# Last tile of a conv, pooling and MLP layer: squares summed on TensorE, table load, MLP start and output norm rearranged

## The diff under test

Four things, all in the last tile (`LAST` = 3). For the norms n2 and n3 of the last tile GpSimd adds six squares, and the last square goes to TensorE as a second matmul into the same bank. ScalarE runs a Ln on one column ahead of the n2 norm's Ln. The first three F1 groups run together: for each chunk k, one matmul of each group. In the output norm VectorE multiplies each chunk by `final_g` as it becomes ready, into `cf`; ScalarE writes the reciprocal root twice, first into SBUF (`tqc[0]`) and then into PSUM; VectorE multiplies chunks 0 to 4 from PSUM, GpSimd chunks 5 to 7 from SBUF, and the stores are issued in the order 0, 1, 5, 2, 3, 6, 4, 7.

```diff
+NPY = 3
+DIRECT = (("n2", LAST), ("n3", LAST))
+ADDS = {nt: 7 * i - sum(d in NORMS[:i] for d in DIRECT) for i, nt in enumerate(NORMS)}
...
 def norm_mean(kind, t):                                  # TensorE
-                q.wait_ge("pool_acc", 7 * n)
-                pe.matmul(psum[b][:, 0:NT], lhsT=oned[:, :], rhs=accN[:, :], start=True, stop=True).then_inc(s["pe_norm"], 1)
+                last = (kind, t) in DIRECT
+                q.wait_ge("pool_acc", ADDS[kind, t] + (6 if last else 7))
+                m = pe.matmul(psum[b][:, 0:NT], lhsT=oned[:, :], rhs=accN[:, :], start=True, stop=not last)
+                if last:
+                    q.wait_ge("act_sq", 8 * n)
+                    m = pe.matmul(psum[b][:, 0:NT], lhsT=oned[:, :], rhs=tq[ADDS[kind, t] % 2][:, :], start=False, stop=True)
+                m.then_inc(s["pe_norm"], 1)
...
 def stage_F(t):                                          # TensorE
+                    together = 3 if t == LAST and jb == 0 else 0
+                    if together:
+                        b3 = [take(("F1", t, jj)) for jj in range(together)]
+                        for k in range(NCH):
+                            q.wait_ge("act_s2", 8 * t + k + 1)
+                            for jj in range(together):
+                                m = pe.matmul(psum[b3[jj]][:, 0:NT], lhsT=wcol(slot, k, jj), rhs=s_t[:, k, :], start=k == 0, stop=k == 7)
+                                if k == 7:
+                                    m.then_inc(s["pe_F1"], 1)
...
 def stage_F(t):                                          # VectorE
+                    if t == LAST:
+                        q.wait_ge("dve_x2", 8 * t + j + 1)
+                        dve.tensor_scalar(out=cf[:, j, :], in0=xch(t, j), scalar1=vecs[:, FG, j:j + 1], scalar2=None, op0=ALU.mult).then_inc(s["dve_yg"], 1)
...
-            norm_apply("n3", LAST, 0, 8)                     # VectorE
+            q.wait_ge("act_rs", NORMN["n3", LAST])
+            q.wait_ge("dve_yg", 8)
+            for j in range(NCH - NPY):
+                dve.tensor_tensor(out=cf[:, j, :], in0=cf[:, j, :], in1=psum[bank_at["norm", "n3", LAST]][:, 0:NT], op=ALU.mult).then_inc(s["dve_y"], 1)
...
+            act.activation(out=sls[:, 0:1], in_=epst[:, 0:1], func=AF.Ln).then_inc(s["act_ln"], 1)
             norm_rs("n2", LAST)                              # ScalarE
...
-            norm_rs("n3", LAST)
+            q.wait_ge("pe_norm", NORMN["n3", LAST])
+            pn = psum[bank_at["norm", "n3", LAST]][:, 0:NT]
+            step(act.activation(out=pn, in_=pn, func=AF.Ln, bias=epst[:, 0:1], scale=1.0))
+            act.activation(out=tqc[0][:, :], in_=pn, func=AF.Exp, scale=-0.5).then_inc(s["act_rsl"], 1)
+            act.activation(out=pn, in_=pn, func=AF.Exp, scale=-0.5).then_inc(s["act_rs"], 1)
...
 def norm_add(kind, t, j):                                # GpSimd
+                if j == 7 and (kind, t) in DIRECT:
+                    return
...
+            q.wait_ge("act_rsl", 1)                          # GpSimd, after stage_F(LAST)
+            q.wait_ge("dve_yg", 8)
+            for j in range(NCH - NPY, NCH):
+                pool.tensor_tensor(out=cf[:, j, :], in0=cf[:, j, :], in1=tqc[0][:, :], op=ALU.mult).then_inc(s["pool_y"], 1)
...
-            for j in range(NCH):                             # SyncE
-                y_out(LAST, j, j + 1)
+            order = sorted(range(NCH), key=lambda j: j if j < NCH - NPY else 2 * (j - NCH + NPY) + 1.5)
+            for j in order:
+                if j < NCH - NPY:
+                    q.wait_ge("dve_y", 8 * LAST + j + 1)
+                else:
+                    q.wait_ge("pool_y", j - NCH + NPY + 1)
+                sp.dma_start(out=yo[LAST][:, j * NT:(j + 1) * NT], in_=cf[:, j, :]).then_inc(s[f"out_y{LAST % 2}"], 16)
```

More of the change, by code:

```diff
@@ L53 @@
 pe_snorm pe_sln pe_conv pe_sconv pe_smp pe_merge
-act_step act_scT act_sq act_h act_rs act_ssq act_srs act_pmS act_sig act_ssig act_rep act_cf act_csq act_u act_su act_gate act_sgate
+act_step act_scT act_sq act_h act_rs act_rsl act_ln act_ssq act_srs act_pmS act_sig act_ssig act_rep act_cf act_csq act_u act_su act_gate act_sgate
 act_s2 act_lsq act_lrs act_silu act_slsq act_slrs act_ssilu act_r2 act_r2s act_merge
 dve_step dve_const dve_cfx dve_hodd dve_tn dve_shs dve_mod dve_a dve_atail dve_sa dve_saes dve_rep dve_cf dve_scf
-dve_pool dve_su dve_spool dve_po dve_co dve_msum dve_spo dve_spls dve_x1 dve_x2 dve_sres dve_y dve_sy
+dve_pool dve_su dve_spool dve_po dve_co dve_msum dve_spo dve_spls dve_x1 dve_x2 dve_sres dve_y dve_yg dve_sy
 dve_lvar dve_lsub dve_lmul dve_slvar dve_sln dve_merge
-pool_step pool_mask pool_acc pool_wq pool_cacc pool_ctail pool_chain pool_spool pool_msum
+pool_step pool_mask pool_acc pool_wq pool_cacc pool_ctail pool_chain pool_spool pool_y pool_msum
 in_c in_bT in_xs in_cwr in_vec in_psc in_pm in_u in_x0 in_x1 in_sh0 in_sh1 in_sh2 in_sh3
@@ L604, in stage_F @@
                         sp = take(("smp", "F1", jb // 2), hold=True)
+                    together = 3 if t == LAST and jb == 0 else 0
[7 more added lines that the diff above has]
+                                    m.then_inc(s["pe_F1"], 1)
                     for jj in range(4):
                         j = jb * 4 + jj
-                        b = take(("F1", t, j))
-                        for k in range(NCH):
+                        b = bank_at["F1", t, j] if jj < together else take(("F1", t, j))
+                        for k in range(0 if jj < together else NCH):
                             q.wait_ge("act_s2", 8 * t + k + 1)
                             m = pe.matmul(psum[b][:, 0:NT], lhsT=wcol(slot, k, jj), rhs=s_t[:, k, :], start=k == 0, stop=k == 7)
-                        m.then_inc(s["pe_F1"], 1)
+                        if jj >= together:
+                            m.then_inc(s["pe_F1"], 1)
                         block_free[bi] = ("pe_F1", 32 * t + j + 1)
@@ L749, in tensor_program @@
             stage_F(LAST)
-            give(norm_mean("n3", LAST), "dve_y", 8 * LAST + 8)
+            give(norm_mean("n3", LAST), "dve_y", 8 * LAST + 8 - NPY)
             assert bl.n == len(PLAN)
@@ L1184, in norm_sq @@
                 else:
-                    i = 7 * (m - 1) + j - 1
+                    i = ADDS[kind, t] + j - 1
                     q.wait_ge("pool_acc", i - 1)
```

## The computation

```python
def _rms(x):
    xf = x.astype(jnp.float32)
    return xf * lax.rsqrt(jnp.mean(xf * xf, axis=-1, keepdims=True) + EPS)

def _layer(x, c, ...):                       # x: (N, T, 1024)
    h = (_rms(x) * (1.0 + sc1) + sh1).astype(dt)
    z = h @ w_in                             # five projections
    ...                                      # GLU + conv + layer norm, pooling, gates
    m = jax.nn.sigmoid(ga) * o_a + jax.nn.sigmoid(gb) * o_b
    x = x + (g1 * (m @ w_out)).astype(dt)
    h2 = (_rms(x) * (1.0 + sc2) + sh2).astype(dt)
    f = jnp.square(jax.nn.relu(h2 @ w_ff1)) @ w_ff2
    x = x + (g2 * f).astype(dt)

y_prompt = (_rms(xp) * final_g).astype(dt)
```

## The kernel as it stood

| what | before |
| --- | --- |
| median of 3 runs | 1147.29 us (1145.31 to 1149.48) |
| the profiled execution, its time | 1139.94 us |
| its span on the slowest core | 1138.4 us |
| spans of the 8 cores | 1129.1 to 1138.4 us |
| TensorE busy | 1037.2 us, 91% of the span |
| chain of waits: TensorE, DMA | 78%, 12% of the span |
| in F1 and F2 at full clock, 49 matmuls | 10.74 us |
| last O matmul, first F1 matmul | ended 996.98 us, started 1005.90 us |
| last F2 matmul | ended 1122.15 us |

### Profiler output for the unedited kernel

One profiled execution on the slowest core, in us unless ns is written; L12 is line 12 of the kernel. 1 busy time (PEld: TensorE's weight loads), 2 busy tenths in 40 slices (PEclk: granted clock), 3 DMA queues, 4 the chain that ended last, 5 costly groups with the idle time before them and its releaser, 6 DMA issues.

```text
span 1138.4 us, 18815 instructions; the slowest of 8 cores (1129.1 to 1138.4 us)
## 1 busy us (share of the span) xinstructions
PE 1037.2 (91%) x6814; PEld 492.5 (43%) x6936; DVE 478.9 (42%) x770; ACT 484.0 (43%) x808; POOL 428.2 (38%) x385
## 2 busy tenths in 40 slices
PE   0597678999999999999999999999999999969994
PEld 0453434544555554444444444444444444424442
DVE  0677444458921225156941323358802242420012
ACT  2265236255556224336456234264564152166310
POOL 6427741631552237342453245630541170410011
PEclk9999889999999999999999999999999999979997
DMA  9999999999799999997677899748967554424412
GB/s 179 189 170 180 181 184 217 225 203 167 128 166 165 179 217 220 251 241 187 142 159 166 195 219 318 210 143 185 231 155 217 189 199 173 148 74 148 148 74 74
DMA packets 40633, 205.36 MB, mean 180 GB/s; under 512 B 4016, under 2 KB 4400, under 8 KB 26544
## 3 DMA queue, kind: packets, MB, share of 16 engines
q0 software_dynamic: 20304, 77.01, 44.9%
q1 hardware_dynamic: 20240, 127.15, 33.3%
HBM read 238.24 MB, written 45.34 MB: 249 GB/s over the span
## 4 chain that ended last, share of the span: by engine, by line
PE 78%; DMA 12%; issue 3%; DVE 2%; POOL 2%; ACT 2%; SPq 0%; POOLq 0%; DVEq 0%; ACTq 0%
PE ps L610 20%; PE ps L632 19%; DMA ring<-wblk 5%; PE ps L519 5%; PE ps L469 5%; PE ps L464 5%; PE ps L567 4%; PE ps L588 4%; PE ps L394 4%; PE ps L544 3%; PE ps L499 3%; DMA wscr<-ring 3%; PE ps L450 1%; DMA xT<-xin 1%; DMA ring<-wscr 1%
## 5 line engine op out<-in xcount | busy, mean ns | idle before, releaser
L610 PE MATMUL ps<-s_t,ring 128*128 128x512 bf16 x987 | 230.6, 383 | 8.6 <-ACT s_t L1208 4.6
L632 PE MATMUL ps<-r2f,ring 128*128 128x512 bf16 x998 | 220.5, 379 | 1.4
L1538 POOL TENSOR_TENSOR accN<-accN,tqn 128x512 f32<-128x512 f32 x84 | 107.2, 1276 | 263.7 <-ACT tqn L1187 260.4
L610 PEld LDWEIGHTS ps<-s_t,ring 128*128 128x128 bf16 x1024 | 97.3, 98 | 131.0 <-issue 23.8
L632 PEld LDWEIGHTS ps<-r2f,ring 128*128 128x128 bf16 x1024 | 99.7, 98 | 118.9
L1514 POOL DMA_DIRECT2D ring<-wblk x72 | 52.9, 736 | 260.8 <-PE ps L469 68.1
L1187 ACT ACTIVATE tqn<-xT 128x512 f32<-128x512 f32 x84 | 52.3, 627 | 195.8 <-DVE xT L1039 151.5
L1039 DVE SCALAR_TENSOR_TENSOR xT<-ps,modT,xT 128x512 f32<-128x512 f32 x32 | 24.0, 750 | 236.6 <-PE ps L632 236.6
L519 PE MATMUL ps<-h,ring 128*128 128x512 bf16 x498 | 114.1, 382 | 8.5 <-DMA ring<-wblk 7.6
L1368 ACT ACTIVATE ps<-ps 128x512 f32<-128x512 f32 x128 | 74.5, 582 | 109.7 <-PE ps L610 109.7
L874 DVE COPY pooled<-aext 32x1040 bf16<-32x1040 bf16 x120 | 85.7, 714 | 1.7
(11 more groups left out here) (145 smaller groups left out, 1236.5 us busy)
## 6 DMA issues: line engine op xcount, KB each, us to landing
ring<-wblk POOLq DMA_DIRECT2D x72, 1024.0 KB, 17.5
ring<-wscr SPq DMA_DIRECT2D x68, 1024.0 KB, 6.7
wscr<-ring SPq DMA_DIRECT2D x32, 1024.0 KB, 11.6
xT<-xin SPq DMA_DIRECT2D x8, 1024.0 KB, 10.6
yo<-xT SPq DMA_DIRECT2D x12, 512.0 KB, 7.1
yo<-xT SPq DMA_DIRECT2D x8, 256.0 KB, 3.2
ncs_old<-sconv SPq DMA_DIRECT2D x1, 1664.0 KB, 20.3
xT<-shist POOLq DMA_DIRECT2D x4, 352.0 KB, 35.3
```

The lines of the kernel that those rows point to most:

```text
L610: m = pe.matmul(psum[b][:, 0:NT], lhsT=wcol(slot, k, jj), rhs=s_t[:, k, :], start=k == 0, stop=k == 7)
L632: m = pe.matmul(psum[b][:, 0:NT], lhsT=slot[:, k * 128:(k + 1) * 128], rhs=r2f[:, k * 512:(k + 1) * 512], start=k == 0, stop=k == 31)
L1538: pool.tensor_tensor(out=accN[:, :], in0=accN[:, :], in1=tq[i % 2][:, :], op=ALU.add).then_inc(s["pool_acc"], 1)
```

## A guess before measuring

TensorE was taken to bound the kernel (91% busy), waiting for a short chain around the second norm and after the last MLP group. Gains 2.0 + 3.1 + 2.4 - 0.2 = 7.3 us gave 1140.0 us, range 1136.0 to 1144.5.

## Timing with the edit

The kernel now needs 0.64% less time.

The changed kernel took 1137.61 us (median of 11 runs) where the kernel before took 1146.21 us beside it: ratio 0.9936, 95% interval 0.9915 to 0.9957, which is 7.3 us of 1146.21 (4.9 to 9.7). In some executions of either kernel the cores of one die show a lower granted clock and the time is longer (one of 1292.4 us here); the ratios and intervals leave these out. A later comparison gave 0.9967 (0.9939 to 0.9996). The changed kernel is faster in both; how much, the time of the slowest core tells only to within some microseconds.

The account below looks back on a forecast made before the run.

Parts of the forecast that it names:

- The wait: Second norm before the last MLP: fewer matmuls for the mean and the table load run meanwhile, gain 2.0 us.
- The MLP start: First three F1 groups of the last MLP: run chunk by chunk instead of about 10.9 us, gain 3.1 us (2.3 to 3.9).
- 24 matmuls cost 0.43 us each until the clock rises: First three F1 groups in the last tile: 0.22 us each after the rise, 7 to 8.6 us in all.
- The last norm: Norm after the last MLP: sums' matmul runs early, the other ends near 1125.0 instead of 1127.4 us, gain 2.4 us.
- The output: Final multiplies and stores: VectorE starts 0.65 us later, its work is split, compute does not limit stores; loss 0.2 us.
- GpSimd's multiplies take twice their time beside VectorE: Output: three multiplies at twice 1.27 us, last store 3.5 us later; part of the 1149 us slower case, slower 0.03.

## Looking back

### Why the prediction was right and where it was off

The prediction was 7.3 us faster, 1140.0 us (1136.0 to 1144.5), as 2.0 us in the wait before the last MLP, 3.1 us at its start, 2.4 us in the last norm and 0.2 us lost at the output. Measured were 1137.6 us and a ratio of 0.9936, 7.3 us of 1146.2; a second comparison gave 0.9967, 3.8 us. In the traces the part of the kernel behind the start of the last tile's last residual before the MLP (the last O residual) shrank from 139.75 to 132.90 us (medians of eight cores). That the sum of the forecast meets the first comparison to the tenth is luck: its terms are off by up to 1.5 us, in both directions.

The main cause: the last MLP's first three output groups run together, so that TensorE has three matmuls instead of one for every chunk that ScalarE hands it. With this the stretch from the first F1 matmul to the last F2 residual (F1 and F2 are the MLP's two products) took 111.8 us instead of 115.7 us. With that part alone undone it took 115.9 and 115.7 us in two runs, and all 3.9 us were gone; with that part alone put into the kernel before, it took 113.0 us, and the kernel's ratio was 0.9957. Most of this is work moved into the paced stretch, not clock: in the 32 core traces of the four kernels whose first group runs alone, the stretch is 114.45 us plus half of the time at half clock behind that group, and with three groups together at full clock throughout it was 111.18 us. So 3.3 us come from the overlap itself, and the remaining 0.6 us from less time at half clock (a cost of 1.2 us before and 0.6 us after, medians).

The wait. The last square goes to TensorE and the table load moves ahead; 2.0 us were forecast. The stretch from the last O residual to the first F1 matmul fell from 8.86 to 6.71 us, 2.15 us, and on three cores from 9.81 us. This step was right.

The MLP start, forecast as 3.1 us (2.3 to 3.9). The mechanism was right and the size was off: "24 matmuls cost 0.43 us each until the clock rises", 7 to 8.6 us, took it for given that the clock would be down as before. Where it was, the term holds: with only this part put into the kernel before, the stretch was 2.7 us shorter. In the changed kernel it never fell on four of eight cores, and on the profiled one the 24 matmuls took 5.74 us, as fast as ScalarE's chunks came; those four cores gained 3.8 to 5.3 us, the median 3.9 us. The clock stayed at 1.00 only where a short wait and the chunk-by-chunk start came together, and there not always. With both, 18 of 24 cores (three kernels) reached the first F1 matmul at 1.00, and 10 of them kept it. With the short wait and one group at a time (two runs), 9 of 16 cores reached it at 1.00 and all 9 lost it during the first group. With the chunk-by-chunk start behind the long wait, all 8 cores reached it at 0.50. And 32 idle matmuls that held the clock at 1.00 through the long wait bought nothing: the clock fell during the first group, which still ran alone, on all 8 cores, 115.7 us. What decides between two cores of one kernel is not shown.

The last norm, whose last square now goes straight to TensorE. 2.4 us were forecast from the profiled core, where the old mean's matmul ran at half clock (2.05 us, now 1.10 us). The mean was ready 2.77 us after the start of the last F2 residual; before, at 5.18 us on four cores (2.4 us gained) and at 4.24 us on the four others (1.5 us). It was sized by the worse half of the cores.

The output. 0.2 us of loss were forecast, with the reason that the stores and not the multiplies set the end. The reason holds, the size does not seem to: on the medians the mean comes 1.9 us sooner and the whole end (last F2 residual to the last instruction) is only 0.2 to 1.1 us shorter, so 0.8 to 1.7 us are given back. Sharing the multiplies with GpSimd ended them 1.5 us sooner, at 8.1 us; but the second exponential delays the first store by 0.5 us, and eight stores issued back to back take SyncE 4.46 us, so that the last one is out 10.1 us after the last residual with or without the sharing. With the sharing alone undone the end took 12.9 us, the shortest of all the kernels tried, against 14.4, 14.3, 13.6 and 13.8 us in the four runs with it, and the ratio was 0.9930 (0.9904 to 0.9957). That the sharing costs time is likely, but not shown: from the first store to the end the medians are 7.6, 8.3 and 8.3 us in the three kernels with the old output and the old norm, 7.7 us with the old output and the new norm, and 8.8, 8.6, 8.0 and 8.1 us with the sharing, and they overlap. The forecast "GpSimd's multiplies take twice their time beside VectorE" as a way to slower did not come: 1.24 us each.

What stays open: why the slowest core's gain differs between the two comparisons (0.9936 and 0.9967). The earlier tiles end at times that differ by up to 17 us from core to core in one execution (995.0 to 1011.9 us for the last O residual), with waits for weight blocks in the chain, and nothing here tested those. Nor is it shown why the mean span with the idle matmuls was 1.8 us shorter than before.

### What to carry to other kernels

Where TensorE restarts after a wait and its input arrives chunk by chunk, give every chunk to several output groups at once. It fills the pace of the producer (3.3 of the 3.9 us here), and full clock was back sooner or never lost (the other 0.6 us). Filling the wait with idle matmuls did not help, as the start behind it still had one matmul a chunk. Before splitting work across engines at the end of a kernel, look at the queue that issues the stores: here multiplies that ended 1.5 us sooner did not bring the last store out sooner. And with eight cores of which the slowest counts, read a change of a few microseconds on all cores from a common event on, since the maximum hides it; and before a clock is blamed for a stretch, plot the stretch against the time at half clock, core by core: what is left at zero is the structure's own.

### What the runs showed of the hardware

- The granted clock fell while TensorE was working, not only while it waited: in the kernel with idle matmuls it was 1.00 with 1.13 us of work in 2.00 us, 0.82 in the 2 us after that with 1.22 us of work, then 0.50 with 1.76 us of work in 2.00 us. The Trainium skill (TensorE: Matmul & The Clock Gate, "HAM oscillation — how this bites in real kernels") tells of a kernel whose short bursts between waits start cold again and again, and advises to reorder the loop so that TensorE stays busy; the chunk-by-chunk start is such a reordering, and the traces agree in direction: 111.8 against 115.9 us, of which the clock's share is under 1 us.
- Of the same program in the same execution, four cores kept the clock through a wait of 3.35 us and the start behind it, and four lost it for some microseconds, two at the end of that wait and two within 1.4 us of the first matmul (MLP of 111.2 us against 112.4 to 113.7 us).
- Where TensorE is the limit, a microsecond at clock 0.50 cost half a microsecond: on 32 cores the MLP stretch was 114.43 to 114.46 us plus half of the half-clock time behind the first group (0.9 to 4.6 us).
- GpSimd's f32 multiply of 128x512 took 1.24 us beside VectorE's running from PSUM, no more than its 1.26 us add of the same size with VectorE idle.
- SyncE's issue of a 256 KB store took 0.56 us of its queue, which bounds eight of them at 4.46 us.
